# First token stage of a hybrid decoder layer: PSUM banks reassigned and TensorE's round reordered

### Which function is being tuned?

```python
D_MODEL = 1024; BATCH = 8; SEQ = 4096; EPS = 1e-6
IN_SPLITS = (256, 128, 64, 512, 512, 512, 512)   # c_q, c_kv, k_pe, rq, rk, rv, rg

def mla_group(c_q, c_kv, k_pe, positions, ...):
    q = (rms_norm(c_q, q_norm_g) @ w_uq).reshape(B, S, 4, 192)
    kv = (rms_norm(c_kv, kv_norm_g) @ w_ukv).reshape(B, S, 4, 128 + 128)
    k_nope, v = kv[..., :128], kv[..., 128:]
    k = concat([k_nope, broadcast(k_pe, 4 heads)])
    q, k = rms_norm(q, q_qk_g), rms_norm(k, k_qk_g)      # then rope on the last 64 of each
    return causal_block_attention(q, k, v)

def retention_group(rq, rk, rv, rg, positions, gn_g):
    q, k, v = rope(rq), rope(rk) * 128 ** -0.5, rv        # 4 heads of 128
    o = retention_chunkwise(q, k, v)                      # chunks of 128, a state [128, 128] per head
    return groupnorm(o) * gn_g * silu(rg)

def reference(...):
    h = rms_norm(x, attn_norm_g)
    c_q, c_kv, k_pe, rq, rk, rv, rg = split(h @ w_in)
    x = x + concat([mla_group(...), retention_group(...)]) @ w_out
    x = x + memory_cross_attention(rms_norm(x, cross_norm_g), ...)
    return x + hierarchical_moe(rms_norm(x, moe_norm_g), ...)
```

### Which lines change?

Three things are altered in `phase_a`. The homes: the transposes of the rotated queries and keys (qkT) go from bank 1 to bank 5, those of the latent queries (qT) from 5 to 1, the key products whose squares are taken (kk) from 6 to 7 and the values (vv) from 7 to 6. TensorE's round: KT moves from after St to just behind T1, and T2 from before Wa to behind it; KT turns begin one round later, which lengthens the loops by one round. The evacuations follow: KT's right after qkT's on ScalarE and ahead of the latent row sums on VectorE, and Vaug's ahead of the squares of the queries and keys on ScalarE.

```diff
--- before.py
+++ after.py
@@ -568,16 +568,16 @@
 
                 def kt_turn(r):
 
-                    return divmod(r - 4, 4) if 4 <= r < NT + 4 else None
+                    return divmod(r - 5, 4) if 5 <= r < NT + 5 else None
 
                 pe_order = []
-                for r in range(-2, NT + 4):
-                    for k, t in (("X", r), ("T1", r - 1), ("T2", r - 1), ("Wa", r), ("Q", r - 2), ("S", r - 1), ("Wq", r), ("U", r - 1), ("K", r - 1),
-                                 ("Wk", r), ("O", r - 1), ("St", r - 1), ("KT", r), ("Wv", r), ("Wg", r)):
+                for r in range(-2, NT + 5):
+                    for k, t in (("X", r), ("T1", r - 1), ("KT", r), ("Wa", r), ("T2", r - 1), ("Q", r - 2), ("S", r - 1), ("Wq", r), ("U", r - 1), ("K", r - 1),
+                                 ("Wk", r), ("O", r - 1), ("St", r - 1), ("Wv", r), ("Wg", r)):
                         if kt_turn(t) if k == "KT" else alive(t):
                             pe_order.append((k, t))
-                home = {"X": (("xT", 4),), "T1": (("qkT", 1),), "T2": (("smT", 2),), "Wa": (("a", 3),), "Q": (("qT", 5),), "S": (("sc", 6),),
-                        "Wq": (("q", 4),), "U": (("uq0", 1), ("uq1", 2)), "K": (("kk", 6), ("vv", 7)), "Wk": (("k", 5),), "O": (("o", 0),),
+                home = {"X": (("xT", 4),), "T1": (("qkT", 5),), "T2": (("smT", 2),), "Wa": (("a", 3),), "Q": (("qT", 1),), "S": (("sc", 6),),
+                        "Wq": (("q", 4),), "U": (("uq0", 1), ("uq1", 2)), "K": (("kk", 7), ("vv", 6)), "Wk": (("k", 5),), "O": (("o", 0),),
                         "St": (("st", 4),), "KT": (("KT", 7),), "Wv": (("v", 3),), "Wg": (("g", 6),)}
                 for k, t in pe_order:
                     for key, b in home[k]:
@@ -723,10 +723,15 @@
                             pv = B[key][:].bitcast(BF16).rearrange("p (c n) -> p c n", n=128)
                             act.copy(out=qpT[b][:], in_=pv[:, 0:4, :])
                             act.copy(out=kpT[b][:], in_=pv[:, 4:8, :]).then_inc(*B.empties(key))
+                        if kt_turn(r) and r % 2 == 0:
+                            to, src, done = kt_out(act, r)
+                            act.activation(out=to, in_=src, func=AF.Copy, scale=gqk[:, 0:1]).then_inc(*done)
+                        if alive(r - 1):
+                            t, b = r - 1, (r - 1) % 2
                             key = ("smT", t)
                             act.wait_ge(*B.full(key))
                             if t >= 8 and t % 4 == 0:
-                                act.wait_ge(*B.full(("KT", t - 1)))
+                                act.wait_ge(*B.full(("KT", t)))
                             pv = B[key][:].bitcast(BF16).rearrange("p (c n) -> p c n", n=128)
                             act.copy(out=ckvT[(t // 4) % 2][:, t % 4, :], in_=pv[:, 0, :])
                             act.copy(out=KTr[:, rows(t)], in_=pv[:, 1, :])
@@ -767,6 +772,9 @@
                             act.activation(out=ckv_b[b][:], in_=B[("a", t)][:, 256:384], func=AF.Copy, scale=s1[:, 10:11]).then_inc(*lb.up())
                         if alive(r - 1):
                             t, s1 = r - 1, sm1[(r - 1) % 4]
+                            key = ("vv", t)
+                            act.wait_ge(*B.full(key))
+                            act.copy(out=Vaug[:, t, :, 0:128], in_=heads(B[key][:])).then_inc(*B.empties(key))
                             if t:
                                 act.wait_ge(*usq(4 * t))
                             if t >= 4:
@@ -785,12 +793,6 @@
                             for h in range(4):
                                 mm = act.activation(out=junkK[:, h, :], in_=B[key][:, h * 128:(h + 1) * 128], func=AF.Square, accum_out=s1[:, 16 + h:17 + h])
                             mm.then_inc(*B.empties(key))
-                            key = ("vv", t)
-                            act.wait_ge(*B.full(key))
-                            act.copy(out=Vaug[:, t, :, 0:128], in_=heads(B[key][:])).then_inc(*B.empties(key))
-                        if kt_turn(r) and r % 2 == 0:
-                            to, src, done = kt_out(act, r)
-                            act.activation(out=to, in_=src, func=AF.Copy, scale=gqk[:, 0:1]).then_inc(*done)
                         if alive(r + 1):
                             t = r + 1
                             act.wait_ge(*d_xt[t % 2](16 * (t // 2 + 1)))
@@ -876,6 +878,9 @@
                             if t >= 4:
                                 dve.wait_ge(*rg(t - 3))
                             dve.scalar_tensor_tensor(out=s1[:, 36:40], in0=eq[:], scalar=s1[:, 1:2], in1=bnag[b][:, :, 1], op0=ALU.mult, op1=ALU.add).then_inc(*bn.up())
+                        if kt_turn(r) and r % 2:
+                            to, src, done = kt_out(dve, r)
+                            dve.tensor_scalar(out=to, in0=src, scalar1=gqk[:, 0:1], scalar2=None, op0=ALU.mult).then_inc(*done)
                         if alive(r):
                             t, s1 = r, sm1[r % 4]
                             dve.wait_ge(*row(5 * t + 5))
@@ -957,9 +962,6 @@
                             if t >= 4:
                                 dve.wait_ge(*rskd(t - 3))
                             dve.tensor_scalar(out=s1[:, 20:24], in0=s1[:, 16:20], scalar1=s1[:, 14:15], scalar2=None, op0=ALU.add).then_inc(*kms.up())
-                        if kt_turn(r) and r % 2:
-                            to, src, done = kt_out(dve, r)
-                            dve.tensor_scalar(out=to, in0=src, scalar1=gqk[:, 0:1], scalar2=None, op0=ALU.mult).then_inc(*done)
 
                 def pa_pool():
                     for t in range(2):
```

### What does the profiler show before the change?

The page is one execution under the profiler, slowest core; times in us unless marked ns, Lnnn a source line. Parts: engine busy times, 40 slices in busy tenths (PEclk is TensorE's granted clock), DMA queues, the critical chain, the costliest instruction groups (busy, mean ns, idle before and its releaser), DMA issues.

```text
span 2320.0 us, 45158 instructions; the slowest of 8 cores (2272.6 to 2320.0 us)
## 1 busy us (share of the span) xinstructions
PE 1706.7 (74%) x12113; PEld 993.5 (43%) x12113; DVE 1080.7 (47%) x3065; ACT 1147.3 (49%) x2899; POOL 863.8 (37%) x937
## 2 busy tenths in 40 slices
PE   0378888888589999999869999999277878771000
PEld 0144444444255555656436666665134444340000
DVE  3568778777633221111235677776324222223343
ACT  1257777777445677778435555554144444441000
POOL 3357777676300000000012344453535344443332
PEclk9689999999799999999978899999689889996555
DMA  9776666665597444332334467664697788888999
GB/s 207 226 143 128 127 128 127 128 127 91 148 240 188 122 116 105 92 87 60 74 121 111 121 161 169 160 163 120 205 311 246 262 266 277 282 283 270 323 322 316
DMA packets 138001, 415.04 MB, mean 179 GB/s; under 512 B 26776, under 2 KB 51992, under 8 KB 132256
## 3 DMA queue, kind: packets, MB, share of 16 engines
q0 software_dynamic: 57152, 188.30, 37.1%
q1 hardware_dynamic: 71392, 190.29, 25.3%
q10 hardware_dynamic: 9216, 33.56, 3.7%
HBM read 447.16 MB, written 185.60 MB: 273 GB/s over the span
## 4 chain that ended last, share of the span: by engine, by line
PE 51%; DMA 22%; ACT 9%; issue 7%; DVE 5%; POOL 2%; SPq 1%; another core or an unknown queue 1%; POOLq 1%; ACTq 1%; DVEq 0%; PEldq 0%
DMA s_xrow<-xs_s,s_xidx 9%; PE bank L632 7%; DMA s_y<-ys_s,s_pos 6%; PE bank L1204 5%; PE bank L1575 5%; PE bank L1229 5%; PE bank L1190 4%; PE bank L1191 4%; PE bank L1539 4%; PE bank L1984 3%; PE bank L1591 3%; DMA tab_s<-s_tb_m 2%; PE bank L1999 2%; ACT s_junkK L786 1%; ACT s_junkQ L778 1%
## 5 line engine op out<-in xcount | busy, mean ns | idle before, releaser
L1241 ACT ACTIVATE s_PTt<-bank,s_rsk 128x512 bf16<-128x512 f32 (+1 forms) x576 | 354.0, 651 | 159.2 <-DVE s_x2t L1290 80.5
L632 PE MATMUL bank<-s_w_all,s_xT 128*128 128x512 bf16 (+1 forms) x1280 | 292.3, 376 | 2.1 <-DVE s_xT L838 1.4
L1204 PE MATMUL bank<-s_Vaug,s_PTt 128*128 128x129 bf16 x2112 | 220.4, 221 | 27.0 <-ACT s_PTt L1241 26.4
L1204 PEld LDWEIGHTS bank<-s_Vaug,s_PTt 128*128 128x128 bf16 x2112 | 162.3, 98 | 147.4 <-issue 43.2
L1190 PE MATMUL bank<-s_QT,s_KTn 128*128 128x512 bf16 (+1 forms) x576 | 209.3, 363 | 15.0 <-DVE s_KTr L1064 15.0
L1984 PE MATMUL bank<-s_wall,s_XsT 128*128 128x512 bf16 x768 | 207.8, 419 | 11.5 <-ACT s_XsT L2010 11.4
L2080 DVE TENSOR_TENSOR s_hid<-bank,s_sa 128x256 bf16<-128x256 f32 x96 | 40.8, 424 | 314.9 <-ACT s_sa L2015 284.6
L1923 POOL DMA_INDIRECT s_wall<-ewb_all,s_widx x96 | 96.6, 1006 | 219.8 <-PE bank L1999 182.9
L632 PEld LDWEIGHTS bank<-s_w_all,s_xT 128*128 128x128 bf16 x1280 | 120.7, 98 | 132.7 <-issue 7.2
L2010 ACT COPY s_XsT<-bank 128x1024 bf16<-128x1024 bf16 x96 | 97.4, 1015 | 157.6 <-PE bank L1976 101.7
L1229 PE MATMUL bank<-s_w_out,s_aoT 128*128 128x512 bf16 x512 | 125.2, 389 | 10.6 <-DVE s_aoT L1284 6.5
(11 more groups left out here) (337 smaller groups left out, 3857.2 us busy)
## 6 DMA issues: line engine op xcount, KB each, us to landing
ys_s<-s_yt SPq DMA_DIRECT2D x96, 512.0 KB
s_xt<-x SPq DMA_DIRECT2D x32, 512.0 KB
ewb_all<-ew_g POOLq DMA_DIRECT2D x32, 512.0 KB
ewb_all<-ew_u POOLq DMA_DIRECT2D x32, 512.0 KB
ewb_all<-ew_d POOLq DMA_DIRECT2D x32, 512.0 KB
s_x2t<-x SPq DMA_DIRECT2D x32, 512.0 KB, 4.8
x_s<-s_x2t ACTq DMA_DIRECT2D x32, 512.0 KB
s_x3t<-x_s SPq DMA_DIRECT2D x32, 512.0 KB
```

Of the source, the lines that this page charges most:

```text
L632: mm = pe.matmul(B[key][:, 0:n], lhsT=xT[b][:, c, :], rhs=w_all[:, c, a:a + n], start=(c == 0), stop=(c == 7))
L1204: mm = pe.matmul(B[key][:, 0:129], lhsT=pt[:, (s - r0) * 128:(s - r0 + 1) * 128], rhs=Vaug[:, j, h, :], start=(j == 0), stop=(j == 4 * i + s))
L1241: act.activation(out=PTt[m % 4][:, 0:n], in_=B[key][:, 0:n], func=AF.Exp, scale=rsk[:, j, h:h + 1]).then_inc(*B.empties(key))
```

### How long did it take before?

| what | us |
|---|---|
| median of 3 runs (lowest to highest) | 2303.78 (2299.71 to 2316.15) |
| profiled execution: its own time | 2321.95 |
| profiled execution: span of the slowest core (5) | 2320.0 |
| spans of the eight cores | 2272.6 to 2320.0 |

### What happened to the run time?

New time over old: 0.9835, so faster.

| | us |
|---|---|
| changed kernel, median of 20 runs | 2273.44 |
| kernel before, median of 20 runs beside it | 2309.28 |
| ratio, 95% interval | 0.9835 (0.9814 to 0.9857) |
| profiled execution of the changed kernel: its own time, span of the slowest core (6) | 2279.76, 2277.7 |

The kernel is 1.65% faster, about 38 us (2309.28 x 0.0165). The medians are of all 20 runs and the ratio compares only those outside the chip's slower state, so it is not quite their quotient. The forecast was 2251 us.

The account below looks back on a forecast made before the run. TensorE's fixed order with two bank waits was taken to bound the token stage; without them VectorE's 12.4 us loop plus allowance gives 12.7 to 12.9 us, saving 1.7 us in some 31 rounds, about 53 us: 2251 us, range 2228 to 2284.

Parts of the forecast that it names:

- TensorE's fixed order sets the pace of the kernel before, stretched by two bank waits: Token stage: TensorE, 84% busy, sets the pace; waits at T1 and KT, 46.6 us per 300, are 2.27 us a round.
- T1's wait of 1.2 us goes with the new homes: Token stage, TensorE: T1's wait for VectorE to empty bank 1, 25.5 us in 300, vanishes as bank 5 is free long before.
- the sum for VectorE's loop: Token stage: VectorE's 7.9 us leg, 7.2 without the KT copy, plus xT copy, hand-over and T2 to Wq make 12.4 us.
- the allowance on top of it: Token stage: 0.2 to 0.5 us a round for U's wait on the QTt copy and jitter, giving 12.7 to 12.9 us.
- The new wait: Token stage, TensorE: U's bank 1 waits for ScalarE's QTt copy, landing about as U comes up; within the 0.2 to 0.5 us.
- the leg that was taken as gapless: Token stage: VectorE runs without a gap from the rotation to the v copy's end, 7.9 us, 7.2 without the KT copy.
- Two times eight projection matmuls plus X and T1 lie between the squares' end and KT: Token stage, TensorE: KT, now sharing bank 7 with kk, comes long enough after the squares that its 21.1 us in 300 vanish.
- The rival, ScalarE as pacer with rounds near 14.8 us: Token stage: KT copy ahead of the latent transposes delays U, Wk and the state 2.5 us a round; 2311 us, no separate chance.

### Why was the prediction right in direction and too high in the gain?

**The main cause.** Most of the gain, 0.94 of 1.17 us a round, comes from TensorE no longer waiting for PSUM bank 7 at the KT product. In the kernel before, KT (one 512-column product a round) was the next to use the bank that the value product had filled, and waited 1.0 us a round (21.1 us in 300, 21 times) for ScalarE's copy of the values, which stood behind eight squares in ScalarE's order. With only that part of the change (KT's new place and bank partner, and the earlier copies) the round of the token stage goes from 14.46 to 13.52 us and the kernel to 0.9849 of its time; the whole change gives 13.29 us and 0.9835. Moving the values' copy ahead of the squares and nothing else gives 13.55 us, and moving KT to another place and bank partner with the copy left late gives 13.52. So what pays is that the wait is gone, whichever edit removes it.

**"TensorE's fixed order sets the pace of the kernel before, stretched by two bank waits": right.** TensorE went from 84 to 92% busy, both waits vanished from the trace, and all of the gain (1.17 us in 31 rounds, 36 us of the measured 38) lies in the rounds of the token stage; from its last xT copy to the first attention product it is 45.1 us before and 45.0 after.

**"T1's wait of 1.2 us goes with the new homes": true only in company.** With the two homes exchanged and nothing else the kernel took 1.001 (0.9988 to 1.0033) of its time: the wait moved from T1 to T2, which followed it and needed bank 2, emptied by the same VectorE products (25.5 us in 300 at T1 before, 24.3 us at T2 then). On top of KT's part, the homes are worth 0.20 us a round (13.52 to 13.32), and T2's move behind Wa 0.03 (13.32 to 13.29). The prediction read the wait at T1 and did not look at who stood behind it.

**The step that failed is the sum for VectorE's loop and the allowance on top of it.** The loop runs from one xT copy to the next. The prediction took its pieces over from the old trace, 12.34 us, put it at 12.4, and allowed 0.2 to 0.5 us for jitter and for U's wait behind QTt, ScalarE's copy of the transposed latent queries: 12.7 to 12.9 us. Measured is 13.29. One round of the traces by the prediction's own terms, core 5:

| stretch of VectorE's loop, us | forecast | changed kernel | with QTt's copy early too |
|---|---|---|---|
| start of the xT copy to the rotation of the queries | 5.14 (copy 0.69, hand-over 0.15, T2 to Wq 4.3) | 5.40 | 5.38 |
| to the end of the v copy | 7.2 | 7.69 | 7.49 |
| to the next xT copy | 0 | 0.13 | -0.07 |
| sum | 12.34 | 13.22 | 12.80 |

(A minus means that an instruction is booked to start just before the end of the one ahead of it.)

The new wait was foreseen, its reach was not. U's wait is 0.48 us a round (10.8 us in 300), and Wk and X stand behind U. The rotation of the keys starts 0.10 us after Wk's end and the xT copy 0.10 us after X's, so that U's wait held VectorE at two places. With QTt's copy put ahead of two squares of ScalarE, U's wait was gone, both places were free and the round was 12.93 us, just outside what had been forecast. So U's wait, with what hung on it, is 0.36 us of the 0.4 to 0.6 us that were missed. It arises because, with T2 behind Wa, ScalarE gets the latent transposes later and idles 1.2 us a round (27.3 us in 300) before its copies. With T2 put back ahead of Wa, U's wait was gone and the one for ckv_b was 1.3 us in 300 in place of 9.6, but T2 waited 1.0 us a round and the round was 13.32 us.

**What remains of the miss** lies on VectorE, and its cause stays open. With QTt's copy early X ends 0.32 us before the xT copy starts, and TensorE waits 0.72 us a round for that copy (0.47 in the changed kernel). With ckv_b's copy early as well, a product of VectorE became 0.9 us longer and the round 0.28 us longer. So VectorE sets the pace there. Of its loop the rotation of the queries comes 0.26 us later than forecast: in the changed kernel it no longer stands behind Wq, which had ended 0.28 us before, but behind a row statistic that had waited 0.22 us for GpSimd. In the leg that was taken as gapless, from the rotation of the queries to the end of the v copy, VectorE stands 0.42 us waiting for ScalarE's copy of the latent keys and values (ckv_b). But that wait alone is not shown to be worth anything: the product behind it, kr_b, ends 0.15 us after GpSimd's ro_b already in the changed kernel, and with ckv_b's copy moved up the wait was gone and the round stayed at 13.28 us.

**"Two times eight projection matmuls plus X and T1 lie between the squares' end and KT": not quite.** In the changed kernel the squares end while those matmuls run, 3.4 us before KT starts. That is still ample, as KT does not wait.

**The rival, ScalarE as pacer with rounds near 14.8 us, did not come.** The KT copy ahead of the latent transposes takes 0.70 us, and ScalarE still waited 0.84 us for T2 behind it; over 300 us that wait is 27.3 us.

The Trainium skill, page "Perfetto Trace Analysis", section "Matmuls", says that independent matmul groups should rotate through different PSUM banks so that the evacuation of one overlaps the next group's matmuls. The trace agrees with that: KT as the next user of the value product's bank cost 1.0 us a round, and with another user of the bank, emptied 3.4 us before, nothing. But with the same two users in the same bank KT did not wait either once the copy between them came before the squares (13.55 us a round).

### What carries over to other kernels?

In a pipeline with fixed orders and fixed banks, ask of each wait on a bank who fills it, who empties it, and which group stands next and waits for the same emptying: a freed group in front of such a one gains nothing (1.001 here). Try the cheapest edit first; one copy moved ahead of some squares gave nearly what the whole rearrangement gave (13.55 against 13.29 us a round, from 14.46). When two waits are taken away, don't carry the other engines' legs over from the old trace as they stand: a later input to one of them (here T2) opens gaps that were not there, and these are to be counted on every engine that waits behind them, also where the wait is too short to be listed (0.2 us twice a round here). Before moving a copy to take a wait away, look at what ends last beside the product that waited (here a GpSimd product, ending 0.15 us before it).

### What did the runs show of the hardware?

A VectorE product between two SBUF operands was held up by a GpSimd product that had started 0.15 us earlier. kr_b, the rotated latent key (128x128, from f32 to bf16), has a median of 354 ns in the changed kernel. With ScalarE's ckv_b copy moved up it started right behind the start of ro_b, a GpSimd product of 1.26 us, and its median was 1263 ns. It ended 0.15 us after ro_b did (410.11 against 409.96), and likewise in all 22 rounds from 200 to 500 us on that core, whether it had taken 0.91 or 1.27 us; ro_b took its 1.26 us throughout. In the changed kernel, too, it ended 0.14 to 0.16 us after ro_b in 21 of 23 rounds; in the other two it started as ro_b ended, beside GpSimd's next product, took 1.23 and 1.38 us and ended as far behind that one. The profile books this as busy time, not as a wait: VectorE's busy time in 200 to 500 us rose from 262.44 to 275.73 us at the same round, with no instruction added. The edit that took a wait of 0.42 us a round from VectorE gained nothing in the round, and on top of the kernel with QTt's copy early it cost 0.28 us a round.

The Trainium skill, page "SBUF — State Buffer", section "SBUF: two separate sides", describes this: VectorE and GpSimd share a pair of SBUF ports as an exclusive lock, which a VectorE operation with two SBUF inputs and a GpSimd one that reads SBUF contend for; the first to start keeps it for the whole instruction, and "the other fully blocks". The trace agrees: the product was not slowed in proportion but ended just behind the other, whenever it had started.
